# The RMSNorm weight moved from the rows of x to the rows of w_in in a one-core decoder step

## The chip, the cores and the metric

The kernel runs on one core of a Trainium2 chip. The metric is the time of one execution on the device, in microseconds (us). A core has five engines with a queue of their own each: TensorE (PE in the profile, its weight loads PEld) multiplies matrices, VectorE (DVE) and ScalarE (ACT) work element by element, GpSimd (POOL) does so too, only in SBUF, and SyncE (SP) issues transfers. They meet at semaphores alone.

## What is computed

One layer of a hybrid decoder on 1024 prompt rows and 8 sample rows of width 1024. What matters here is its entrance:

```python
def rms_norm(x, g):
    xf = x.astype(F32)
    y = xf * lax.rsqrt(jnp.mean(xf * xf, axis=-1, keepdims=True) + RMS_EPS)
    return (y * g.astype(F32)).astype(x.dtype)

def layer_prompt(x, mem, lw):
    hn = rms_norm(x, g_n)
    fox_qkv, fox_f, nsa_q, nsa_kv, nsa_g, pool_u, mem_q, z = split_projection(
        jnp.einsum('btd,de->bte', hn, w_in))
    ...
    mem_kv = jnp.einsum('bmd,de->bme', mem, w_mkv).reshape(B, N_MEM, 2, H_MEM, HEAD_DIM)
    ...
```

Behind it come four head groups (softmax attention with a forget bias, a sparse attention with three branches, a trailing mean, attention into 256 memory rows), a gate silu(z), the output projection and a last RMSNorm. Since (y * g) @ w_in = y @ (g[:, None] * w_in), the vector g can be multiplied into either side of the projection. The memory rows and `w_mem_kv` have no norm.

## The kernel before

All products are of float32 quality: each operand is split into a high part that TensorE takes exactly and a residual, and a product is three matmuls (`passes`: high x high, high x low, low x high).

**Items.** The rows of x come in blocks of 128, items 0 to 7, item 8 is the sample rows, items 9 and 10 are the memory rows. For an item ScalarE squares and sums the row (`square`, with the root behind it), VectorE takes the reciprocal and multiplies the row by it and by g (`normalise`, into `xn`), TensorE turns the block (`item`, eight transposes into banks 6 and 7), ScalarE writes the high part `hh` (`hi`), and VectorE the residual `hl` (`lo`). For this, g stands in all 128 partitions (`gbc`): ScalarE's queue loads it as one row of 4 KB (`g_row`), TensorE spreads it by two matmuls with a row of ones, VectorE copies the two halves out of PSUM.

**Weight tiles.** `TILES` lists 31 tiles of 128 columns: 0 and 1 memq, 2 foxk, 3 and 4 `w_mem`, 5 foxk, 6 and 7 `w_mem`, 8 the 16 columns of the forget and branch gates, then 9 to 30, all of `w_in`. A tile m is loaded by SP into `WR[:, m % 2]`, split by GpSimd into `WH` and `WL` (`split`: per half of four k-steps, a multiplication by one into WH, rounding it, and a subtraction into WL), and used by TensorE (`project`, `chunk`, `project_half`, `project_chunk`). There are two slots: the split of tile m waits until TensorE has ended tile m - 2, and the load of tile m until the split of m - 2 has ended (`load_w`). TensorE waits for the first half of the split at k-step 0, for the second at k-step 4:

```python
            def weights(m, k):
                if k in (0, 4):
                    pe.wait_ge(s_split, 2 * m + (1 if k == 0 else 2))
```

A tile of x is 72 matmuls (three column groups, eight k-steps, three passes); a tile of the memory rows is 24, with 256 columns.

**Order.** Each engine's program is written out by hand; `STEPS` sets the order of the main pieces on TensorE, VectorE and ScalarE. It begins with items 0, 1, 2, then halves of the projections of tiles 0 and 1 between the items, then tile 2 and so on. GpSimd has an order of its own: the splits of tiles 0 to 9, constants and masks, tiles 10 to 13, mask additions with tile 14 between them, tiles 15 to 22, and directly behind tile 22 the gate spreads of the sparse attention (`gate_spread`, for which TensorE waits in `values` before it turns a unit's sums, L868), then tiles 23 to 30. Pairs of tiles stand in loops (`Fori`) at most places.

**Lines in the profile.** L670: transposes of the items. L676 to L678: the three passes. L1332 and L1335: `square` and the root. L1644 and L1645: `normalise`. L1654: `lo`. L2220 and L2222: the two operations of `split`. L2317: `gate_spread`. L818, L840, L864: scores, turning and values of the attentions.

Of the kernel before, what the change touches and what calls it, by code (L numbers as in the profile page):

```python
# [29 lines left out]
P = 128  # L30
# [206 lines left out]
def build(nc, x_p, x_s, c_fox, c_lf, c_nsa, st_win, st_pool, c_mem, ptab, mem_p, norm_g, w_in, b_f, pe_, w1,  # L237
# [3 lines left out]
    with ExitStack() as ctx:  # L241
# [68 lines left out]
        SLC = sb("SLC", [P, 1])  # L310
        BC = sb("BC", [P, SCB])
# [93 lines left out]
        gbc = OB[:, 6144:7168]  # L405
        g_row, one_row = OB[0:1, 7168:8192], OB[0:1, 8192:8192 + P]
# [19 lines left out]
        def bk(i):  # L426
            return PS[:, i, :]
# [54 lines left out]
        s_gm = sem("s_gm")  # L482
        s_gc = sem("s_gc")
# [7 lines left out]
        s_wcp = sem("s_wcp")  # L491
        s_split = sem("s_split")
# [137 lines left out]
        def _(pe):  # L630
# [592 lines left out]
            for step, n in STEPS:  # L1223
                if step == "item":
                    if n == 0:
                        pe.wait_ge(s_pc, 1)
                        pe.wait_ge(s_gb, 16)
                        for half in range(2):
                            mm(bk(4 + half), one_row, g_row[:, half * 512:(half + 1) * 512], start=True,
                               stop=True).then_inc(s_gm, 1)  # L1230
# [71 lines left out]
        def _(act):  # L1302
# [163 lines left out]
            act.dma_start(g_row, norm_g).then_inc(s_gb, 16)  # L1466
# [149 lines left out]
        def _(dve):  # L1616
# [18 lines left out]
            def normalise(i):  # L1635

                rows = NB if i == 8 else P
                dve.wait_ge(s_std, i + 1)
                dve.wait_ge(s_x[i % 4], 16 * (i // 4 + 1))
                if i == 0:  # L1640
                    dve.wait_ge(s_gc, 2)
                if i >= 2:
                    dve.wait_ge(s_itT, 2 * (i - 1))
                link(v.reciprocal(rms[0:rows, 16 + i:17 + i], rms[0:rows, 16 + i:17 + i]))  # L1644
                v.scalar_tensor_tensor(out=xn[0:rows, i % 2, :], in0=xr[0:rows, i % 4, :],  # L1645
                                       scalar=rms[0:rows, 16 + i:17 + i], in1=gbc[0:rows, :],
                                       op0=ALU.mult, op1=ALU.mult).then_inc(s_xn, 1)
# [216 lines left out]
            for step, n in STEPS:  # L1864
                if step == "item":
                    if n == 0:
                        for half in range(2):
                            dve.wait_ge(s_gm, half + 1)
                            v.tensor_copy(gbc[:, half * 512:(half + 1) * 512], bk(4 + half)).then_inc(s_gc, 1)
                        normalise(0)  # L1870
                    if n == 2:
                        lo(n)
                    if n < 8:
                        normalise(n + 1)
                    if n != 2:
                        lo(n)
# [318 lines left out]
        def _(pool):  # L2195
# [14 lines left out]
            g.memset(one_row, 1.0)  # L2210
# [15 lines left out]
            def split_pair(it):  # L2226
                for s in range(2):
                    used, landed, count = it * 2 + (s - 1), it * 16 + 16, it * 2 + (s + 1)
                    pool.wait_ge(s_proj, used)
                    split(s, landed, WH[:, s, :, :], WL[:, s, :, :], count)  # L2230
# [10 lines left out]
            pool.wait_ge(s_w[0], 80)  # L2241
            g.tensor_tensor(WH[:, 0, :, 0:16], WR[:, 0, :, 0:16], ones[:, :, 0:16], ALU.mult).then_inc(s_wcp, 2)
            pool.wait_ge(s_wcp, 18)
# [435 lines left out]
```

## Time and profile before

| what | value |
|---|---|
| median of 3 runs | 746.2 us (746.0 to 747.57) |
| the profiled execution, its own time | 746.82 us |
| its span, first to last instruction | 745.1 us |
| TensorE busy | 712.2 us (96%), 5652 matmuls |
| VectorE, ScalarE, GpSimd busy | 358.3, 277.6, 193.9 us |
| mean granted TensorE clock | 0.988 |
| first projection starts at | 16.86 us |
| GpSimd's 60 split multiplications and 60 subtractions | 67.0 and 82.7 us |

Busy time is an average over parts of the program with different limits. Whether an engine is late is read from the timeline of a place: each row has a start, a duration, the engine, the line, and in brackets how long the engine stood idle before it and who released it. Matmul ends are modelled, so starts are compared.

### The profile page before, as it was taken

How to read it: one execution, taken by the hardware profiler on the slowest of the kernel's cores; microseconds unless marked ns; L12 is line 12 of the kernel's file. 1: busy time of each engine (PE TensorE's matmuls, PEld its weight loads, DVE VectorE, ACT ScalarE, POOL GpSimd, SP SyncE). 2: the span in 40 equal slices, each digit the busy share in tenths (PEclk: the TensorE clock that was granted, in tenths of full speed). 3: DMA queues.
4: the chain of work that ended last, by engine and by line, in shares of the span. 5: the costliest groups of instructions: out<-in, count | busy, mean ns of one | idle time of the engine just before them, and what ended most of it. 6: DMA issues, size and time to landing. Idle time of an engine off the chain costs nothing.

```text
span 745.1 us, 15135 instructions
## 1 busy us (share of the span) xinstructions
PE 712.2 (96%) x5652; PEld 618.3 (83%) x5652; DVE 358.3 (48%) x765; ACT 277.6 (37%) x637; POOL 193.9 (26%) x246
## 2 busy tenths in 40 slices
PE   4999999998999999999999999999999999999996
PEld 3999868995778999999956777899988888877774
DVE  6723374424772302413467777559542227624343
ACT  6522373323673304311155777602132226312121
POOL 5147550252120420520231122337322220000000
PEclk9999999999999999998999999999999999999999
DMA  8524300442403656140410000003435677587541
GB/s 270 162 59 122 89 1 16 129 128 105 170 2 99 191 139 201 51 115 27 161 26 4 2 2 1 2 21 84 128 103 172 178 218 219 174 273 240 195 127 59
DMA packets 104105, 83.22 MB, mean 112 GB/s; under 512 B 10142, under 2 KB 97645, under 8 KB 103962
## 3 DMA queue, kind: packets, MB, share of 16 engines
q1 hardware_dynamic: 101664, 79.99, 35.4%
q10 hardware_dynamic: 2370, 2.28, 1.0%
q8 instruction: 45, 0.74, 0.4%
q14 instruction: 26, 0.21, 0.1%
HBM read 72.62 MB, written 13.87 MB: 116 GB/s over the span
## 4 chain that ended last, share of the span: by engine, by line
PE 84%; DVE 5%; ACT 4%; issue 3%; SPq 2%; POOL 1%; DMA 1%; DVEq 0%; ACTq 0%; POOLq 0%
PE PS L676 18%; PE PS L678 17%; PE PS L677 17%; PE PS L864 6%; PE PS L818 5%; PE PS L928 5%; PE PS L840 4%; ACT PP L1422 2%; PE PS L1061 1%; DVE PP L1731 1%; PE PS L1156 1%; PE PS L868 1%; SPq L2533 1%; PE PS L809 1%; PE PS L670 1%
## 5 line engine op out<-in xcount | busy, mean ns | idle before, releaser
L676 PE MATMUL PS<-HH,WH 128*128 128x344 f32 (+1 forms) x752 | 257.2, 342 | 3.0 <-DVE HL L1654 1.5
L678 PE MATMUL PS<-HH,WL 128*128 128x344 f32 (+1 forms) x752 | 251.8, 335 | 0.0
L677 PE MATMUL PS<-HL,WH 128*128 128x344 f32 (+1 forms) x752 | 251.7, 335 | 0.0
L676 PEld LDWEIGHTS PS<-HH,WH 128*128 128x128 f32 x752 | 142.8, 190 | 14.0 <-issue 3.9
L678 PEld LDWEIGHTS PS<-HH,WL 128*128 128x128 f32 x752 | 143.0, 190 | 5.8
L677 PEld LDWEIGHTS PS<-HL,WH 128*128 128x128 f32 x752 | 143.0, 190 | 5.5
L2220 POOL TENSOR_TENSOR WH<-WR,onesc 128x512 fp32r<-128x512 f32 x60 | 67.0, 1117 | 287.0 <-PE PS L678 168.1
L2222 POOL TENSOR_TENSOR WL<-WR,WH 128x512 fp32r<-128x512 f32 x60 | 82.7, 1379 | 4.7
L1432 ACT ACTIVATE PP<-PP,stat 128x640 f32<-128x640 f32 (+4 forms) x60 | 53.0, 890 | 13.7 <-DVE stat L1731 13.7
L1323 ACT ACTIVATE AUG<-PS 128x512 f32<-128x512 f32 (+3 forms) x73 | 43.2, 593 | 29.1 <-PE PS L840 29.0
L1786 DVE COPY AUG<-PS 128x512 f32<-128x512 f32 (+2 forms) x64 | 40.3, 643 | 26.1 <-PE PS L840 26.0
L840 PE MATMUL PS<-identr,PR 128*128 128x128 f32 x472 | 49.5, 250 | 2.2 <-DVE AUG L1786 1.2
L864 PEld LDWEIGHTS PS<-AUG,NAT 128*64 128x64 f32 x640 | 35.0, 137 | 18.3 <-issue 12.1
L818 PE MATMUL PS<-AUG 64*128 64x512 f32 (+2 forms) x216 | 45.7, 537 | 4.7 <-DVE stat L1731 2.5
L864 PE MATMUL PS<-AUG,NAT 128*64 128x128 f32 (+1 forms) x640 | 46.1, 289 | 3.1 <-ACT AUG L1323 3.0
L840 PEld LDWEIGHTS PS<-identr,PR 128*128 128x128 f32 x472 | 43.6, 141 | 3.7 <-DVE AUG L1786 1.8
L1323 ACT ACTIVATE NAT<-PS 128x512 f32<-128x512 f32 (+1 forms) x37 | 20.9, 565 | 67.6 <-PE PS L783 29.3
L1600 ACT ACTIVATE WR<-PP 128x1024 f32<-128x1024 f32 x8 | 8.5, 1060 | 82.8 <-DVE PP L2183 82.8
L1731 DVE CUSTOM_DVE_ANT_0 PP<-PS,OB 128x512 f32<-128x512 f32 (+7 forms) x48 | 29.6, 665 | 14.0 <-PE PS L818 13.1
L928 PE MATMUL PS<-OB,PP 128*128 128x161 f32 x256 | 35.5, 300 | 0.0
L928 PEld LDWEIGHTS PS<-OB,PP 128*128 128x128 f32 x256 | 35.2, 189 | 0.1
L2055 DVE COPY NAT<-PS 128x512 f32<-128x512 f32 x16 | 11.1, 692 | 49.2 <-PE PS L1061 49.2
(380 smaller groups left out, 918.6 us busy)
## 6 DMA issues: line engine op xcount, KB each, us to landing
WR<-in_w_in SPq DMA_DIRECT2D x26, 512.0 KB, 5.0
PP<-in_nsa_w SPq DMA_DIRECT2D x16, 512.0 KB, 4.8
OB<-in_x_prompt SPq DMA_DIRECT2D x8, 512.0 KB, 4.9
out<-NAT SPq DMA_DIRECT2D x2, 2048.0 KB, 7.7
PP<-in_cache_fox_kv SPq DMA_DIRECT2D x32, 128.0 KB, 2.2
WR<-in_x_prompt SPq DMA_DIRECT2D x8, 512.0 KB, 5.6
out<-PP SPq DMA_DIRECT2D x8, 512.0 KB, 2.9
out<-in_state_nsa_win SPq DMA_DIRECT2D x1, 4088.0 KB
```

The costliest lines, as they stand in the source:

```text
L676: mm(out, lhs[0], rhs[0], start=(k == 0), stop=False)
L677: mm(out, lhs[0], rhs[1], start=False, stop=False)
L678: return mm(out, lhs[1], rhs[0], start=False, stop=(k == KC - 1))
L818: last = mm(bk(score_bank(u, e) + (skip + c) // 4)[:, at:at + n * P], q[r, i * P:(i + 1) * P], k[e][r, (k0 + c) * P:(k0 + c + n) * P], sta ...
L840: last = tr(bk(turn_bank(u, g))[:, (f - f0) * P:(f - f0 + 1) * P].bitcast(F32R), PPR[:, p0:p0 + P], identr[:, :])
L864: mm(bk(bank)[e * DH:(e + 1) * DH, c], v, p_, start=(b == 0), stop=(b == (1 if what == "mem" else nk - 1)))
L928: last = mm(bk(3 * kind + e)[:, 0:R_ALL + 1], w1s[:, n % 4, jj, e * P:(e + 1) * P], FT[:, j, :], start=(j == 0), stop=(j == NJ - 1))
L1323: return act1(out, in_, ACT.Copy)
L1432: last = act1(PP[:, c:c + nk * P], PP[:, c:c + nk * P], ACT.Exp, bias=stat[:, k:k + 1], scale=-1.0, accum_out=stat[:, 16 + k:17 + k])
L1786: v.tensor_copy(turned_p(u - 1, f, n), bk(turn_bank(u - 1, g))[:, 0:n * P]).then_inc(s_cD, 1)
L2220: g.tensor_tensor(hi_[:, ks, :], WR[:, s, ks, :], ones[:, ks, :], ALU.mult).then_inc(s_wcp, 1)
L2222: g.tensor_tensor(lo_[:, ks, :], WR[:, s, ks, :], hi_[:, ks, :].bitcast(F32), ALU.subtract).then_inc(s_split, 1)
```

## The change

The row of g, its spreading and `gbc` go. g is loaded by ScalarE's queue in two transfers of 512 elements straight into columns of 128 partitions (`norm_gain`, four columns each in unused columns of `rms`): partition p of column k holds element 128k + p, which is the gain of row p of k-step k of every weight tile. `normalise` multiplies a row block by its scale alone. Every tile of `w_in` is multiplied by the gain in `WR`, in place, ahead of its split: GpSimd does it per half inside `split` (with a semaphore wait between the steps), for the gate tile in two small operations; tile 0 is done by VectorE (`first_gains`, between `normalise(1)` and `lo(0)`, after tile 0 has landed), and GpSimd waits for that. The tiles of `w_mem` stay as they are. Since scaled and unscaled tiles alternate there, GpSimd's loops over tiles 2 to 7 are written out.

```diff
-                if i == 0:
-                    dve.wait_ge(s_gc, 2)
...
-                v.scalar_tensor_tensor(out=xn[0:rows, i % 2, :], in0=xr[0:rows, i % 4, :],
-                                       scalar=rms[0:rows, 16 + i:17 + i], in1=gbc[0:rows, :],
-                                       op0=ALU.mult, op1=ALU.mult).then_inc(s_xn, 1)
+                v.tensor_scalar(xn[0:rows, i % 2, :], xr[0:rows, i % 4, :], rms[0:rows, 16 + i:17 + i], None,
+                                ALU.mult).then_inc(s_xn, 1)
+
+            def first_gains():
+
+                dve.wait_ge(s_gb, 32)
+                dve.wait_ge(s_w[0], 16)
+                for half in range(2):
+                    ks = slice(half * 4, half * 4 + 4)
+                    v.tensor_tensor(WR[:, 0, ks, :], WR[:, 0, ks, :],
+                                    norm_gain[half].unsqueeze(2).to_broadcast([P, 4, P]), ALU.mult).then_inc(s_wg0, 1)
...
                     if n == 0:
-                        for half in range(2):
-                            dve.wait_ge(s_gm, half + 1)
-                            v.tensor_copy(gbc[:, half * 512:(half + 1) * 512], bk(4 + half)).then_inc(s_gc, 1)
                         normalise(0)
...
+                    if n == 0:
+                        first_gains()
...
-            act.dma_start(g_row, norm_g).then_inc(s_gb, 16)
+            for half in range(2):
+                act.dma_start(norm_gain[half], norm_g[0][half * 512:(half + 1) * 512]
+                              .rearrange("(k p) -> p k", p=P)).then_inc(s_gb, 16)
...
-            def split(s, landed, hi_, lo_, count):
+            gains = [n_.unsqueeze(2).to_broadcast([P, 4, P]) for n_ in norm_gain]
+
+            def split(s, landed, hi_, lo_, count, scaled=True, first=False):
 
                 pool.wait_ge(s_w[s], landed)
                 for half in range(2):
                     ks = slice(half * 4, half * 4 + 4)
-                    g.tensor_tensor(hi_[:, ks, :], WR[:, s, ks, :], ones[:, ks, :], ALU.mult).then_inc(s_wcp, 1)
-                    pool.wait_ge(s_wcp, count * 2 + (half - 1))
+                    if first:
+                        pool.wait_ge(s_wg0, half + 1)
+                    if scaled:
+                        g.tensor_tensor(WR[:, s, ks, :], WR[:, s, ks, :], gains[half], ALU.mult).then_inc(s_wcp, 1)
+                        pool.wait_ge(s_wcp, count * 4 + (2 * half - 3))
+                    g.tensor_tensor(hi_[:, ks, :], WR[:, s, ks, :], ones[:, ks, :],
+                                    ALU.mult).then_inc(s_wcp, 1 if scaled else 2)
+                    pool.wait_ge(s_wcp, count * 4 + (2 * half - 2))
...
-            for s in range(2):
-                split(s, 16, WH[:, s, :, :], WL[:, s, :, :], s + 1)
-            with pool.Fori(1, 3) as it:
-                split_pair(it)
-            with pool.Fori(3, 4) as it:
-                split_pair(it)
+            pool.wait_ge(s_gb, 32)
+            split(0, 16, WH[:, 0, :, :], WL[:, 0, :, :], 1, scaled=False, first=True)
+            split(1, 16, WH[:, 1, :, :], WL[:, 1, :, :], 2)
+            split_pair(1, (True, False))
+            split_pair(2, (False, True))
+            split_pair(3, (False, False))
```

VectorE's program at the start, before: L1869 is the copy of g out of PSUM, OB holds x and `xn`, HL is the residual.

```order
L1869 COPY OB<-PS 128x512 x2
L1644 RECIPROCAL rms<-rms 128x1
L1645 SCALAR_TENSOR_TENSOR OB<-OB,rms 128x1024
L1644 RECIPROCAL rms<-rms 128x1
L1645 SCALAR_TENSOR_TENSOR OB<-OB,rms 128x1024
L1654 TENSOR_TENSOR HL<-PS,HH 128x4x128 x2
```

The same place of the changed kernel (its lines are numbered anew):

```order
L1638 RECIPROCAL rms<-rms 128x1
L1639 TENSOR_SCALAR OB<-OB,rms 128x1024
L1638 RECIPROCAL rms<-rms 128x1
L1639 TENSOR_SCALAR OB<-OB,rms 128x1024
L1648 TENSOR_TENSOR WR<-WR,rms 128x512 x2
L1656 TENSOR_TENSOR HL<-PS,HH 128x4x128 x2
```

The two copies ahead of the first scaling are gone, and two multiplications of tile 0 stand ahead of the first residuals.

GpSimd's program around tile 22, before: the split's four operations, then the first gate spreads (XT) and the first addition of a gated part (OB).

```order
L2220 TENSOR_TENSOR WH<-WR,onesc 128x512
L2222 TENSOR_TENSOR WL<-WR,WH 128x512
L2220 TENSOR_TENSOR WH<-WR,onesc 128x512
L2222 TENSOR_TENSOR WL<-WR,WH 128x512
L2317 TENSOR_TENSOR XT<-fga,stat 128x128 x2
L2327 TENSOR_TENSOR OB<-OB,XT 128x128
```

The same place of the changed kernel, where `rms` is the gain:

```order
L2225 TENSOR_TENSOR WR<-WR,rms 128x512
L2227 TENSOR_TENSOR WH<-WR,onesc 128x512
L2230 TENSOR_TENSOR WL<-WR,WH 128x512
L2225 TENSOR_TENSOR WR<-WR,rms 128x512
L2227 TENSOR_TENSOR WH<-WR,onesc 128x512
L2230 TENSOR_TENSOR WL<-WR,WH 128x512
L2329 TENSOR_TENSOR XT<-fga,stat 128x128 x2
L2339 TENSOR_TENSOR OB<-OB,XT 128x128
```

Each half has one operation more, and the gate spreads stand behind both.

## Rows read from the trace of the kernel before

**Rows 1.** Page: busy us, share of the span, instructions of each engine.

```profile
PE 712.2 (96%) x5652; PEld 618.3 (83%) x5652; DVE 358.3 (48%) x765; ACT 277.6 (37%) x637; POOL 193.9 (26%) x246
```

**Rows 2.** Waits of TensorE: waiter, awaited, us in total, times, longest us.

```profile
PE PS L670 <- DVE HL L1654: 2.9, 2, 1.9
...
PE PS L868 <- POOL XT L2317: 0.5, 1, 0.5
```

**Rows 3.** Timeline, tile 2: start us, us, engine, line, operation, [idle before, releaser].

```profile
43.99 1.04 POOL L2220 TENSOR_TENSOR WH<-WR,onesc 128x512 fp32r<-128x512 f32 x1 [21.67 <-PE PS L678]
...
47.59 1.29 POOL L2222 TENSOR_TENSOR WL<-WR,WH 128x512 fp32r<-128x512 f32 x1
...
49.30 0.32 PE L676 MATMUL PS<-HH,WH 128*128 128x344 f32 x1
```

**Rows 4.** Timeline, tile 5: end of its split, and the fifth k-step.

```profile
67.66 1.28 POOL L2222 TENSOR_TENSOR WL<-WR,WH 128x512 fp32r<-128x512 f32 x1
...
68.99 0.42 PE L676 MATMUL PS<-HH,WH 128*128 128x344 f32 x1 [0.27 <-POOL WL L2222]
```

**Rows 5.** Timeline, behind tile 22: TensorE and the first gate spread.

```profile
381.81 1.13 PE L818 MATMUL PS<-AUG 64*128 64x512 f32 x4 [1.12 <-ACT AUG L1323]
...
384.03 0.40 POOL L2317 TENSOR_TENSOR XT<-fga,stat 128x128 f32<-128x128 f32 x1
...
384.48 0.28 PE L868 MATMUL PS<-identr,XTR 128*128 128x128 f32 x1 [0.52 <-POOL XT L2317]
...
398.37 0.54 PE L840 MATMUL PS<-identr,PR 128*128 128x128 f32 x4 [0.82 <-DVE AUG L1786]
```

**Rows 6.** Timeline, tile 11: end of its split, and the fifth k-step.

```profile
146.03 1.30 POOL L2222 TENSOR_TENSOR WL<-WR,WH 128x512 fp32r<-128x512 f32 x1
...
150.03 0.32 PE L676 MATMUL PS<-HH,WH 128*128 128x344 f32 x1
```

**Rows 7.** Timeline, the head.

```profile
5.79 0.30 ACT L1335 ACTIVATE rms<-rms,epsc 128x1 f32<-128x1 f32 x1
...
7.37 1.28 DVE L1645 SCALAR_TENSOR_TENSOR OB<-OB,rms 128x1024 f32<-128x1024 f32 x1
...
9.03 1.92 POOL L2220 TENSOR_TENSOR WH<-WR,onesc 128x512 fp32r<-128x512 f32 x1 [6.83 <-DMA WR<-in_w_in]
...
10.12 1.29 DVE L1654 TENSOR_TENSOR HL<-PS,HH 128x512 fp32r<-128x512 f32 x2
...
11.02 1.28 POOL L2222 TENSOR_TENSOR WL<-WR,WH 128x512 fp32r<-128x512 f32 x1
...
11.52 1.86 DVE L1645 SCALAR_TENSOR_TENSOR OB<-OB,rms 128x1024 f32<-128x1024 f32 x1
...
16.86 0.66 PE L676 MATMUL PS<-HH,WH 128*128 128x344 f32 x1 [1.48 <-DVE HL L1654]
```

**Rows 8.** Groups of VectorE by form: count, then busy us, mean ns, idle before.

```profile
L2105 DVE TENSOR_SCALAR OB<-OB,cs 128x513 f32<-128x513 f32 x1 | 0.5, 492 | 0.0
```

**Rows 9.** Transfers: issues, KB each, us from issue to landing; the gate columns.

```profile
WR<-in_w_in SPq DMA_DIRECT2D x1, 48.0 KB, 2.9
...
WR<-in_w_in SPq DMA_DIRECT2D x1, 16.0 KB, 2.2
```

**Rows 10.** Stretches: length, busy us of PE, PEld, DVE, ACT, POOL, granted clock, DMA.

```profile
174.89:178.30 3.41, 1.75 (x8) 0.73 (x10) 2.89 (x7) 1.11 (x4) 3.24 (x3) 1.00 0.00 0
178.31:181.70 3.39, 3.39 (x12) 1.14 (x10) 0.34 (x1) 0.48 (x2) 0.00 (x0) 0.50 0.69 208
380.40:383.80 3.40, 2.28 (x22) 1.18 (x20) 3.32 (x9) 1.78 (x3) 3.24 (x3) 1.00 0.01 4
```

**Rows 11.** Timeline, tile 24: its split's first and last operation, and the fifth k-step.

```profile
506.89 1.66 POOL L2220 TENSOR_TENSOR WH<-WR,onesc 128x512 fp32r<-128x512 f32 x1 [8.75 <-DMA WR<-in_w_in]
...
512.86 2.14 POOL L2222 TENSOR_TENSOR WL<-WR,WH 128x512 fp32r<-128x512 f32 x1
...
518.67 0.32 PE L676 MATMUL PS<-HH,WH 128*128 128x344 f32 x1
```

More of the change, by code:

```diff
@@ L310, in build @@
         SLC = sb("SLC", [P, 1])
+        norm_gain = [rms[:, 9:13], rms[:, 25:29]]
         BC = sb("BC", [P, SCB])
@@ L404, in build @@
         xn = OB[:, 4096:6144].rearrange("p (s c) -> p s c", s=2)
-        gbc = OB[:, 6144:7168]
-        g_row, one_row = OB[0:1, 7168:8192], OB[0:1, 8192:8192 + P]
         def pair_slot(q, nat_=None, pp_=None, vw_=None):
@@ L481, in build @@
         s_gb = sem("s_gb")
-        s_gm = sem("s_gm")
-        s_gc = sem("s_gc")
         s_std = sem("s_std")
@@ L491, in build @@
         s_wcp = sem("s_wcp")
+        s_wg0 = sem("s_wg0")
         s_split = sem("s_split")
@@ L1226, in _ @@
                         pe.wait_ge(s_pc, 1)
-                        pe.wait_ge(s_gb, 16)
-                        for half in range(2):
-                            mm(bk(4 + half), one_row, g_row[:, half * 512:(half + 1) * 512], start=True,
-                               stop=True).then_inc(s_gm, 1)
                     item(n)
@@ L1866, in _ @@
                     if n == 0:
-                        for half in range(2):
-                            dve.wait_ge(s_gm, half + 1)
-                            v.tensor_copy(gbc[:, half * 512:(half + 1) * 512], bk(4 + half)).then_inc(s_gc, 1)
                         normalise(0)
@@ L2209, in _ @@
             g.memset(epsc[:, :], EPS)
-            g.memset(one_row, 1.0)
             g.memset(onesc[:, :], 1.0).then_inc(s_pc, 1)
             ones = onesc[:, 0:1].unsqueeze(2).to_broadcast([P, KC, P])
-            def split(s, landed, hi_, lo_, count):
+            gains = [n_.unsqueeze(2).to_broadcast([P, 4, P]) for n_ in norm_gain]
+            def split(s, landed, hi_, lo_, count, scaled=True, first=False):
                 pool.wait_ge(s_w[s], landed)
@@ L2224, in split, with split_pair @@
                     pool.wait_ge(s_split, count * 2 + (half - 1))
-            def split_pair(it):
+            def split_pair(it, scaled=(True, True)):
                 for s in range(2):
@@ L2229, in split_pair @@
                     pool.wait_ge(s_proj, used)
-                    split(s, landed, WH[:, s, :, :], WL[:, s, :, :], count)
+                    split(s, landed, WH[:, s, :, :], WL[:, s, :, :], count, scaled[s])
             pool.wait_ge(s_pc, 1)
-            for s in range(2):
-                split(s, 16, WH[:, s, :, :], WL[:, s, :, :], s + 1)
-            with pool.Fori(1, 3) as it:
-                split_pair(it)
-            with pool.Fori(3, 4) as it:
-                split_pair(it)
+            pool.wait_ge(s_gb, 32)
[4 more added lines that the diff above has]
+            split_pair(3, (False, False))
             pool.wait_ge(s_wg, 16)
@@ L2241, in _ @@
             pool.wait_ge(s_w[0], 80)
+            for half in range(2):
+                ks = slice(half * 4, half * 4 + 4)
+                g.tensor_tensor(WR[:, 0, ks, 0:16], WR[:, 0, ks, 0:16], gains[half][:, :, 0:16], ALU.mult).then_inc(s_wcp, 1)
+            pool.wait_ge(s_wcp, 34)
             g.tensor_tensor(WH[:, 0, :, 0:16], WR[:, 0, :, 0:16], ones[:, :, 0:16], ALU.mult).then_inc(s_wcp, 2)
-            pool.wait_ge(s_wcp, 18)
+            pool.wait_ge(s_wcp, 36)
             g.tensor_tensor(WL[:, 0, :, 0:16], WR[:, 0, :, 0:16], WH[:, 0, :, 0:16].bitcast(F32), ALU.subtract).then_inc(s_split, 2)
```

## The prediction

> **What bounds the kernel now.** I began with the page's list of engines: TensorE is busy for 712.2 of 745.1 us, GpSimd for 193.9 [rows 1]. By this average TensorE is the bound and GpSimd has time to spare; it does not say whether that time is spare where the change spends it. So the second view was the list of what TensorE waits for [rows 2]: in the head it waits for VectorE, and for GpSimd in the gate spread, 0.5 us. The third view was the timeline of GpSimd beside TensorE. For each weight tile I read when the second half of its split ended and when TensorE began the fifth k-step, the first that needs it. Two scaled tiles have next to nothing to spare: tile 2, 0.4 us [rows 3], and tile 5, none, since TensorE waits 0.27 us for it already [rows 4]. A wait of that length means that GpSimd finished just then; whatever is put ahead of that finish lengthens it one for one. Behind the split of tile 22 GpSimd goes straight on to the first gate spread, for which TensorE also waits [rows 5]. Of the other scaled tiles the tightest is tile 11, with 2.7 us [rows 6].
>
> **The head (0 to 16.86 us).** TensorE's first projection starts at 16.86 us, behind VectorE's residuals of row block 2 [rows 7]. Before, the chain begins with the norm vector's load, two matmuls and two copies, and only then comes the first normalisation, at 7.37. Without them it waits for its own scale alone: ScalarE's root ends at 6.09, the reciprocal takes 0.2, so it can start near 6.3, about 1.0 us sooner. It is also shorter: the nearest row, a multiplication by one scalar over 513 columns, takes 492 ns [rows 8], against 1.28 us for 1024 columns with two tensors, so about 0.75 us. But the gain does not travel. VectorE's next new work, the two multiplications of tile 0 by the gain, needs tile 0's weights, and those are there at 9.03 us, where GpSimd takes them up. Two such operations (the pair of residuals, of the same width, takes 1.29 us) end at 10.3, so the residuals of block 0 start at 10.3 instead of 10.12. Next comes the scaling of block 2: before, 1.86 us from 11.52, because GpSimd's subtraction of 11.02 to 12.30 was running. If it runs unhindered now, it ends near 12.5 and the residuals of block 1 start 0.85 us sooner; if it still stands behind a GpSimd operation, it ends near 13.4 as before and nothing is won.
>
> The Trainium skill, SBUF — State Buffer, section "SBUF: two separate sides", says that VectorE and GpSimd share a port pair that one of them holds for a whole instruction, and it counts a one-tensor VectorE operation in a two-port mode among those that take it. That speaks against this part of the change: by it the head gives nothing, against 0.85 us by the shorter duration alone. The 1.86 us row agrees for two tensors; no row here shows a one-tensor operation beside GpSimd.
>
> The gain now comes as 1024 pieces of 4 bytes in two transfers instead of one row. The nearest rows are the gate columns, 1024 pieces of 16 and of 48 bytes, which land in 2.2 and 2.9 us [rows 9]; so the gain is there by about 4.5 us, long before 9.03. What it takes from the x and weight loads beside it is not shown: 0 to 0.7 us (the difference of those two rows). I take -0.2 for the head, near its blocked end, because the 1.86 us row is the only one of this place; the ends are -0.85 and +0.7.
>
> **GpSimd's multiplication.** Each half of a scaled tile gets one more operation. The nearest row multiplies 128x512 by a broadcast one: 1.04 us [rows 3], and 0.08 to the next start; 1.12 a half, 2.24 a tile. The other end is the subtraction of two full tensors, 1.29 us: 1.37 and 2.74.
>
> Tile 2: its split cannot begin before TensorE ends tile 0, whose buffers it takes, so it starts at 43.99 as now. Its second half ends at 47.59 + 1.29 + 2.24 = 51.12; with the 0.05 us from end to start that tile 5 shows (68.94 to 68.99 [rows 4]) TensorE starts at 51.17 instead of 49.30: **+1.87 us**.
>
> Tile 5: GpSimd starts it directly behind tile 4, whose start hangs on TensorE's end of tile 2, so everything shifts alike. TensorE waits for its second half already: the full **+2.24 us**, in two pieces (about 1.0 before the first k-step, the rest before the fifth).
>
> Tile 22 and the first gate spread: the split begins when TensorE ends tile 20 and runs 2.24 us longer; behind it in GpSimd's queue stand the spreads. TensorE, which goes on at 384.48 now, goes on at 386.72 [rows 5]. What is late next is all behind that matmul: the turning of the next unit, its scores, VectorE's maxima. A later wait of TensorE for VectorE (0.82 us at 398.37) may take some back; I take about half of it, so **+1.8 us**, with 1.4 and 2.24 as ends.
>
> Clock: there TensorE stands still for 1.12 and then 2.75 us (383.97 to 386.72). The nearest row is the stretch 174.89 to 178.30, where TensorE was busy for 1.75 of 3.41 us: the granted clock of the stretch behind it is 0.50, the 1.2 GHz level [rows 10]. With 2.28 busy of 3.40, as at the gate spread before, it stays at 1.00. The new wait takes more from the 2.28 than lies between it and the 1.75, so I expect a fall. A stretch of 3.4 us at half the clock leaves 1.7 us of work undone, the most it can cost; part lies beside waits that exist anyway: **+1.0 us**.
>
> Tile 24: its operations run beside VectorE's sums; a subtraction of 1.29 us takes 2.14 [rows 11]. Four operations take 506.89 to 515.00, 2.03 each; six would end at 519.1, where TensorE wants the half at 518.67. VectorE's own work thins out by then: **+0.3 us**, between 0 and 1.1.
>
> Edits at nothing: the other scaled tiles (2.24 us or, at the high end, 2.74, against 2.7 and more to spare); the gate tile's two small multiplications, an eighth of a tile's columns each way, hidden under tile 7's matmuls; the loads that SP issues behind a later split end, 2.24 us later each, whose data lie 5 us or more ahead of use; GpSimd's loops written out.
>
> **Sum.** 1.87 + 2.24 + 1.8 + 1.0 + 0.3 - 0.2 = +7.0 us. The profiled execution took 746.82 us (span 745.1), so 753.8 by its own time; against the median of the three runs, 746.2, it is **753.2 us**.
>
> **Rivals.** First, the clock doesn't fall at the gate spread: the sum without that term, +6.0, is 752.2 us. For it: 1.12 and 0.52 us of waiting leave it at 1.00 there now.
>
> Second, it falls at tiles 2 and 5 too, where TensorE then stands for about 1.7 us at a time: 7.0 + 2 x 1.3 = 9.6, so 755.8 us. Against it: dense matmuls stand on both sides there, while the stretch at 174.89 holds 8 matmuls in all.
>
> Third, faster: the head gains all that its rows hold, 1.0 (no vector load) + 0.5 (shorter first scaling) + 1.1 (1.86 to 0.75), 2.6 us, because tile 0 lands early enough. With a cost of c for a half on GpSimd, tiles 2, 5 and 22 add 6c - 0.8 (2 x 0.4 us of spare or given back), which breaks even at c = 0.57: GpSimd's multiplication would have to take half of its nearest row. At c = 0.4 the time is 746.2 + 1.6 - 2.6 = 745.2 us. Against it: 1.04 us in every undisturbed row of that shape, and tile 0's arrival at 9.03. Between this and the forecast lies no effect at all, if the head pays for the waits.
>
> **How the numbers follow.** Forecast 0.53, first rival 0.28, second 0.12, third 0.03, about nothing 0.04. The range leaves out the third, the no-effect case and most of the second, and takes in the bounds: low, 1.87 + 2.24 + 1.4 - 0.85 = 4.7, 750.9; high, with 2.74 a tile (+1.5), the head at +0.7, tile 24 at 1.1 and the gate spread at 2.24, 7.0 + 1.5 + 0.9 + 0.8 + 0.4 = 10.6, 756.8, where all high ends would have to meet. So 750.4 (half a microsecond under the low end, for the runs' own spread) to 755.9. A measurement of this kernel tells some 0.2% (1.5 us) from no change: faster by more 0.03, within 0.04, slower 0.93.
>
> **What would show it.** Right: in the timeline after, three places where TensorE waits for GpSimd, near 51, 71 and 388 us, about 1.7, 1.0 + 1.7 and 2.7 us long; a multiplication on WR of about 1.04 us ahead of every split half of a scaled tile; a first projection between 16.0 and 17.5 us; the granted clock at 0.50 for a stretch behind 388. Wrong: no waits at tiles 2 and 5, a first projection at 15 us or sooner, or new waits of TensorE for loads.

## The result, and the profile after

The changed kernel takes 756.07 us in the median (755.53 to 759.46), beside 746.1 us for the kernel before in the same comparison: a ratio of 1.013, 95% interval 1.0103 to 1.0158, so 9.7 us more on 746.2. A second comparison gave 756.67 against 747.08, ratio 1.0133 (1.011 to 1.0157). The forecast was 753.2, in a range of 750.4 to 755.9: the direction is right, the size about 3 us too small, and the first median stands 0.2 us over the upper end. The profiled execution took 755.79 us, with a span of 754.1 against 745.1.

The page's list of engines (busy us, share of the span, instructions), to be read beside [rows 1]:

```profile
PE 710.7 (94%) x5648; PEld 618.6 (82%) x5648; DVE 362.9 (48%) x765; ACT 277.6 (37%) x637; POOL 249.0 (33%) x297
```

The waits of TensorE (waiter, awaited, us in total, times, longest), beside [rows 2]:

```profile
PE PS L668 <- DVE HL L1656: 5.9, 2, 4.3
PE PS L674 <- POOL WL L2230: 4.0, 3, 1.4
...
PE PS L866 <- POOL XT L2329: 2.7, 1, 2.7
```

TensorE's work is the same. GpSimd has 55 us more of it and is still idle for two thirds of the span, yet TensorE now waits for it three times in the projections (4.0 us, where the list before has one wait of 0.3 us) and 2.7 us at the gate spread. Its waits for VectorE's residuals in the head went from 2.9 to 5.9 us.

The timelines, each row with its start, its length, and in brackets the idle time before it and what ended that. First the weight tiles, against [rows 3, 4]:

```profile
45.50 1.04 POOL L2225 TENSOR_TENSOR WR<-WR,rms 128x512 f32<-128x512 f32 x1 [20.46 <-PE PS L676]
...
52.66 0.42 PE L674 MATMUL PS<-HH,WH 128*128 128x344 f32 x1 [1.36 <-POOL WL L2230]
...
71.30 0.40 PE L674 MATMUL PS<-HH,WH 128*128 128x344 f32 x1 [1.31 <-POOL WL L2230]
74.79 0.42 PE L674 MATMUL PS<-HH,WH 128*128 128x344 f32 x1 [1.36 <-POOL WL L2230]
```

GpSimd starts tile 2 at 45.50 instead of 43.99, since tile 0 ended 1.51 us later. The fifth k-step of tile 2 begins 3.36 us later than before, so 1.85 of that is the multiplication; that of tile 5 begins 5.80 later, another 2.44. The two together cost 4.29 us, counted from GpSimd's start of tile 2.

The gate spread, against [rows 5]:

```profile
387.79 1.13 PE L816 MATMUL PS<-AUG 64*128 64x512 f32 x4 [1.12 <-ACT AUG L1317]
...
392.23 0.76 POOL L2329 TENSOR_TENSOR XT<-fga,stat 128x128 f32<-128x128 f32 x2
...
392.69 0.28 PE L866 MATMUL PS<-identr,XTR 128*128 128x128 f32 x1 [2.74 <-POOL XT L2329]
```

The matmul ahead of the wait is 5.98 us late, the one behind it 8.21; by the end of tile 21's projection 7.70 us are left. The place costs 1.72.

The head, against [rows 7]:

```profile
2.87 1.37 SPq L2367 DMA_DIRECT2D OB<-in_x_prompt  x1
4.29 1.71 SPq L2380 DMA_DIRECT2D WR<-in_w_in  x1
...
6.40 0.75 DVE L1639 TENSOR_SCALAR OB<-OB,rms 128x1024 f32<-128x1024 f32 x1
...
7.41 1.06 ACT L1326 ACTIVATE NAT<-OB 128x1024 f32<-128x1024 f32 x1 [1.25 <-DMA OB<-in_x_prompt]
...
10.83 1.29 DVE L1648 TENSOR_TENSOR WR<-WR,rms 128x512 f32<-128x512 f32 x2 [0.95 <-DMA WR<-in_w_in]
12.04 1.28 DVE L1656 TENSOR_TENSOR HL<-PS,HH 128x512 fp32r<-128x512 f32 x2
...
13.10 1.28 POOL L2230 TENSOR_TENSOR WL<-WR,WH 128x512 fp32r<-128x512 f32 x1
...
13.43 1.50 DVE L1639 TENSOR_SCALAR OB<-OB,rms 128x1024 f32<-128x1024 f32 x1
...
18.41 0.66 PE L674 MATMUL PS<-HH,WH 128*128 128x344 f32 x1 [1.48 <-DVE HL L1656]
```

Here is what the prediction did not have: tile 0's weights are there at 10.8 us instead of 9.03, the second block of x rows 1.4 us later, and the first projection starts 1.55 us late. The transfers of the first 14 us (KB each, median us from issue to landing) say where:

```profile
OB<-in_x_prompt SPq DMA_DIRECT2D x6, 512.0 KB, 6.7
WR<-in_w_in SPq DMA_DIRECT2D x2, 512.0 KB, 9.0
...
rms<-in_norm_g ACTq DMA_DIRECT2D x2, 2.0 KB, 6.6
```

The same view of the kernel before:

```profile
OB<-in_x_prompt SPq DMA_DIRECT2D x7, 512.0 KB, 5.3
WR<-in_w_in SPq DMA_DIRECT2D x2, 512.0 KB, 7.6
```

Each of the gain's two transfers, 2 KB in pieces of 4 bytes, needs 6.6 us.

Last, TensorE's granted clock: stretches with their length, busy us of PE, PEld, DVE, ACT, POOL, the granted clock and DMA; the gate spread's wait with what follows, and a place near the end:

```profile
389.95:393.36 3.41, 0.67 (x8) 0.68 (x9) 1.20 (x6) 2.51 (x9) 2.88 (x4) 1.00 0.01 2
393.36:396.78 3.42, 3.42 (x35) 2.34 (x35) 2.71 (x8) 1.89 (x4) 0.85 (x2) 1.00 0.01 2
623.60:627.00 3.40, 3.40 (x100) 3.00 (x99) 1.23 (x1) 0.46 (x1) 0.00 (x0) 1.00 1.15 279
627.00:630.40 3.40, 3.40 (x14) 3.38 (x14) 3.21 (x9) 1.47 (x2) 0.00 (x0) 0.50 0.51 136
```

And the same place of the kernel before:

```profile
619.40:622.80 3.40, 3.40 (x23) 3.38 (x24) 3.27 (x9) 1.47 (x2) 0.00 (x0) 1.00 0.53 139
```

Behind the gate spread the clock stayed at 2.4 GHz (1.00). It was at 1.2 GHz (0.50) at 627.0 us instead, in the last weight tile, where before it was at 1.00; that tile ends 9.20 us late after one that ended 7.68 late, so this stretch cost 1.5 us. So the span's 9.0 us are 1.55 (head), 4.29 (tiles 2 and 5), 1.72 (gate spread), 1.5 (627 us), 9.1 in all, with a few tenths gained and lost elsewhere.

### The profile page after: what moved, and what is told of

The parts are those of the page before. It is cut to its first block, busy times and chain, and to the rows that moved or that the text cites. A ratio compares the mean times of both kernels' runs of the same rounds, so it can differ in the third digit from the quotient of the medians.

```text
span 754.1 us, 15225 instructions
## 1 busy us (share of the span) xinstructions
PE 710.7 (94%) x5648; PEld 618.6 (82%) x5648; DVE 362.9 (48%) x765; ACT 277.6 (37%) x637; POOL 249.0 (33%) x297
## 4 chain that ended last, share of the span: by engine, by line
PE 85%; DVE 4%; ACT 3%; POOL 3%; issue 2%; DMA 2%; SPq 1%; POOLq 0%; DVEq 0%; ACTq 0%
PE PS L674 18%; PE PS L676 17%; PE PS L675 17%; PE PS L862 6%; PE PS L816 5%; PE PS L926 5%; PE PS L838 4%; PE PS L1059 2%; ACT PP L1416 2%; DVE PP L1733 1%; PE PS L1154 1%; PE PS L866 1%; POOL WL L2230 1%; DMA WR<-in_w_in 1%; PE PS L807 1%
## 5 line engine op out<-in xcount | busy, mean ns | idle before, releaser
L2225 POOL TENSOR_TENSOR WR<-WR,rms 128x512 f32<-128x512 f32 x50 | 54.6, 1092 | 220.0 <-PE PS L676 130.6
```

The source lines that it names most:

```text
L2225: g.tensor_tensor(WR[:, s, ks, :], WR[:, s, ks, :], gains[half], ALU.mult).then_inc(s_wcp, 1)
```

## Experiments

The theory that the runs test: three waits for GpSimd (6 us), a head that is late because the gain's 4-byte pieces hold the loads back (1.5 us), and the clock. The rivals: VectorE's two operations on tile 0 make the head late wherever the loads land; the multiplications cost through the port that GpSimd shares with VectorE, not through their place; the added work makes the clock fall near the end.

Single executions of one kernel scatter by some microseconds, and most of that goes with the mean granted clock: the kernel before took 742.1 us at a mean clock of 0.997 and 750.8 at 0.984, over 67 executions. One straight line through all executions below, with a level of its own for each kernel, falls by 0.53 us for each 0.001 and leaves 0.95 us of scatter. "Level" is each kernel's time on that line at a clock of 0.990, less that of the kernel before (747.3); it is good to about 0.3 us for ten executions and 0.5 for four. The 67 executions of the kernel before were taken in three groups, which stand at 747.6, 747.0 and 747.2 on this line, so a few tenths can belong to the group.

| kernel | median us | ratio in its comparison (95%) | executions | mean clock | level us |
|---|---|---|---|---|---|
| before | 747.39 | | 67 | 0.9905 | 0 |
| changed | 756.22 | 1.0133 (1.011 to 1.0157) | 10 | 0.9857 | +7.3 |
| e1 loads alone | 747.71 | 1.002 (0.9998 to 1.0043) | 10 | 0.9892 | +0.4 |
| e2 ones on GpSimd | 753.68 | 1.0093 (1.0061 to 1.0125) | 6 | 0.9895 | +6.1 |
| e3 x side alone | 746.07 | 0.9984 (0.9961 to 1.0007) | 10 | 0.9899 | -1.3 |
| e4 early gain | 750.48 | 1.0052 (1.0033 to 1.0071) | 10 | 0.9921 | +3.8 |
| e5 gain by rows | 752.96 | 1.0098 (1.0064 to 1.0133) | 4 | 0.9885 | +5.5 |
| e6 tile 0 on GpSimd | 755.63 | 1.0133 (1.0104 to 1.0162) | 4 | 0.9852 | +6.2 |
| e7 all mended | 747.51 | 1.0008 (0.9991 to 1.0026) | 12 | 0.9908 | +0.6 |
| e9 tile 5 on ScalarE | 747.12 | 1.001 (0.9986 to 1.0033) | 12 | 0.9890 | -0.2 |
| e10 tile 22 alone | 749.95 | 1.0028 (1.0003 to 1.0054) | 12 | 0.9892 | +1.9 |

**e1: the loads alone.** The kernel before, with

```
             act.dma_start(g_row, norm_g).then_inc(s_gb, 16)
+            for half in range(2):
+                act.dma_start(norm_gain[half], norm_g[0][half * 512:(half + 1) * 512]
+                              .rearrange("(k p) -> p k", p=P)).then_inc(s_gx, 16)
```

> The kernel before with one thing added: the gain's two column loads (1024 pieces of 4 bytes) from the changed kernel, issued by ScalarE behind the row load that is there. Nobody reads them or waits for them. Theory A (the pieces delay the x rows and tile 0's weights, and that is the head's loss): second row block's square at 7.3 instead of 6.0 us, tile 0 taken up by GpSimd at 10.8 instead of 9.03, the first projection at 18.3 instead of 16.86, time 1.5 us over before (747.6). Rival B (the head's loss is VectorE's order: two operations on tile 0 stand ahead of the first residuals): the head as before, 16.9, time 746.1. Nothing else moves by either.

Measured: tile 0 taken up at 10.35, the first projection at 17.31, level +0.4. From the timeline, GpSimd's row and TensorE's:

```profile
10.35 1.04 POOL L2225 TENSOR_TENSOR WH<-WR,onesc 128x512 fp32r<-128x512 f32 x1 [8.16 <-DMA WR<-in_w_in]
...
17.31 0.66 PE L678 MATMUL PS<-HH,WH 128*128 128x344 f32 x1 [1.48 <-DVE HL L1659]
```

Neither expectation holds. The pieces do hold tile 0 back, by 1.3 us (here they are issued 0.55 us later than in the changed kernel), but where nobody on the chain waits for tile 0 only 0.45 us of that comes out.

**e2: the multiplications alone.** The kernel before with GpSimd's program of the changed kernel and a column of ones:

```
+            gains = [ones[:, 0:4, :], ones[:, 4:8, :]]
...
+                    if scaled:
+                        g.tensor_tensor(WR[:, s, ks, :], WR[:, s, ks, :], gains[half], ALU.mult).then_inc(s_wcp, 1)
```

> The kernel before with GpSimd's program of the changed kernel, but multiplying by a column of ones: the same multiplications in the same places (tile 0 has none), no column loads, nothing changed on VectorE, ScalarE and TensorE. Theory A: the head as before (first projection at 16.9); TensorE waits for GpSimd at tiles 2, 5 and in the gate spread, +1.85, +2.3 and +1.8, so 5.9 us over before: 752.0. Rival C (the fall of the clock near 627 us is made by the added multiplications and not by where the kernel's end falls): the granted clock is 0.50 for a stretch near 625 too, and the time is 753.5.

Measured: the first projection at 16.65, the waits as in the changed kernel (two of their rows below, from the timeline), level +6.1 for an expected 5.9.

```profile
51.05 0.42 PE L676 MATMUL PS<-HH,WH 128*128 128x344 f32 x1 [1.37 <-POOL WL L2228]
...
391.05 0.28 PE L868 MATMUL PS<-identr,XTR 128*128 128x128 f32 x1 [2.73 <-POOL XT L2326]
```

So these 6 us come from GpSimd's multiplications: no load and no other engine's program was changed. This profile too has a stretch of 0.50 near the end, at 625.7 us, as rival C has it; the next kernel takes that reading away.

**e3: the x side alone.** The changed kernel without gain loads, without VectorE's operations on tile 0, and with GpSimd's program of before.

```
-                    if n == 0:
-                        first_gains()
```

> The changed kernel without the weight's part: x rows are only scaled by their root mean square, the gain is neither loaded nor multiplied in (this part of the computation is left out). It leaves the gain that the removed operations bring. Theory A: the first scaling starts near 6.3 and takes 0.75 us, so x side and residuals are done sooner, but tile 0's split sets the pace of GpSimd and of VectorE beside it: first projection between 15.5 and 16.3, time 0.6 to 1.4 us under before, 745.1 (middle). Rival (the prediction's third rival: the head gives all that its rows hold): first projection at 14.3, 743.5. Rival (nothing: the port of GpSimd and the weights' arrival hide it): 16.9, 746.1.

Measured: the first projection at 15.68, level -1.3: inside the expectation, and the most that the removed operations can give. In its profile TensorE is 1.18 us ahead of the kernel before at 16.9 us, but only 0.57 ahead from 22 us on, so a part of what the head gains can be lost again right behind it. From the timeline, the scaling that runs beside GpSimd, and the first projection:

```profile
10.48 1.39 DVE L1636 TENSOR_SCALAR OB<-OB,rms 128x1024 f32<-128x1024 f32 x1
...
15.68 0.65 PE L674 MATMUL PS<-HH,WH 128*128 128x344 f32 x1 [1.48 <-DVE HL L1652]
```

And the stretch in the last weight tile, columns as above:

```profile
618.80:622.20 3.40, 3.40 (x14) 3.40 (x13) 2.16 (x8) 1.29 (x5) 0.00 (x0) 0.50 0.52 146
```

With no multiplication anywhere, the clock is at 0.50 in the last weight tile all the same. Rival C falls.

**e4: multiplying ahead of the wait.** The changed kernel, with GpSimd's multiplications moved up:

```
+                if scaled and not done:
+                    gain(s, landed)
+                else:
+                    pool.wait_ge(s_w[s], landed)
+                if used is not None:
+                    pool.wait_ge(s_proj, used)
                 for half in range(2):
...
-                    if scaled:
-                        g.tensor_tensor(WR[:, s, ks, :], WR[:, s, ks, :], gains[half], ALU.mult).then_inc(s_wcp, 1)
...
+            gain(1, 48)
+            split(0, 48, WH[:, 0, :, :], WL[:, 0, :, :], 5, False, used=3, ahead=2)
```

> The changed kernel with one move: GpSimd multiplies both halves of a tile by the gain before it waits for TensorE to free the split's buffers, and tile 5 ahead of tile 4's wait. Same operations, same loads, same head. Theory A (the three stalls are the multiplications' 2.24 us a tile standing between the freed buffer and the split): waits of TensorE for GpSimd at 49 to 52, 70 to 75 and 390 us fall to those of before (0.4 or less), and 1.85 + 2.3 + 1.8 us come off: 750.1, with the fall of the clock near the end (1.45 us) still there; without it 748.7. Rival D (the multiplications cost by holding the port against VectorE, wherever they stand): less than half comes off, 753 or more.

Measured: level +3.8, so half of the 7.3 goes. At tile 2 TensorE no longer waits for GpSimd, and at the gate spread the wait is 0.51 us as before. But the stall of tile 5 stays: TensorE's delay grows from 1.47 to 3.21 us over tile 4 and to 3.91 over tile 5, as the timeline has it:

```profile
60.96 2.04 POOL L2222 TENSOR_TENSOR WR<-WR,rms 128x512 f32<-128x512 f32 x2 [5.62 <-DMA WR<-in_w_in]
...
65.51 0.36 PE L674 MATMUL PS<-MR,WH 128*128 128x256 f32 x1 [0.55 <-POOL WL L2241]
67.95 0.38 PE L674 MATMUL PS<-MR,WH 128*128 128x256 f32 x1 [0.80 <-POOL WL L2241]
70.51 0.39 PE L674 MATMUL PS<-HH,WH 128*128 128x344 f32 x1 [0.77 <-POOL WL L2241]
```

The idle time ahead of tile 5's multiplication ends with its load: the weights are there only at 60.9 us, when TensorE has just freed the buffers for tile 4. Rival D (the port) falls at tiles 2 and 22, where the same operations stand elsewhere and cost nothing; its time, 753 or more, is not reached.

**e5: the gain in 8 pieces.** The changed kernel, with

```
-            for half in range(2):
-                act.dma_start(norm_gain[half], norm_g[0][half * 512:(half + 1) * 512]
-                              .rearrange("(k p) -> p k", p=P)).then_inc(s_gb, 16)
+            act.dma_start(g_rows, norm_g[0].rearrange("(k p) -> k p", p=P)).then_inc(s_gb, 16)
...
+                        mm(bk(4)[:, 0:KC], g_rows, ident[0:KC, 0:KC], start=True, stop=True).then_inc(s_gm, 1)
```

> The changed kernel with the gain loaded as 8 pieces of 512 bytes and turned by one small matmul on TensorE, copied by VectorE to where GpSimd and VectorE read it; all else as in the changed kernel. Theory (the 1024 pieces of 4 bytes hold back the x rows and tile 0's weights; VectorE's two operations on tile 0 stand ahead of the first residuals, so the weights' late landing reaches the first projection): weights of tile 0 there at 9.1 instead of 10.8 us, first projection at 16.7 instead of 18.41, 1.7 us under the changed kernel run beside it. Rival (the two operations on VectorE cost it wherever the weights land): first projection at 18 or later, under 0.5 us.

Measured: level 1.8 us under the changed kernel (+5.5 against +7.3), and in the timeline

```profile
8.95 1.29 DVE L1651 TENSOR_TENSOR WR<-WR,rms 128x512 f32<-128x512 f32 x2 [0.57 <-DMA WR<-in_w_in]
10.16 1.28 DVE L1659 TENSOR_TENSOR HL<-PS,HH 128x512 fp32r<-128x512 f32 x2
...
16.52 0.66 PE L677 MATMUL PS<-HH,WH 128*128 128x344 f32 x1 [1.47 <-DVE HL L1659]
```

The weights are there at 8.9, the first projection starts at 16.52: 1.89 us sooner. The loads in 4-byte pieces make the head late. VectorE's two operations behind timely weights leave it 0.34 us ahead of the kernel before; what they cost all the same is read under e7.

This profile also has a wait that the changed kernel's has not, at tile 11:

```profile
153.06 0.43 PE L677 MATMUL PS<-HH,WH 128*128 128x344 f32 x1 [0.75 <-POOL WL L2236]
```

The clock did not fall near 130 us here, TensorE came to tile 11 sooner, and GpSimd's longer split was late.

**e6: tile 0 on GpSimd, the pieces kept.** The changed kernel without `first_gains`, and

```
-            split(0, 16, WH[:, 0, :, :], WL[:, 0, :, :], 1, scaled=False, first=True)
+            split(0, 16, WH[:, 0, :, :], WL[:, 0, :, :], 1)
```

> The changed kernel with tile 0 multiplied by GpSimd like the other tiles, and not by VectorE; the loads in 1024 pieces stay. Theory as above: weights of tile 0 still land at 10.8, but the first residuals no longer stand behind them (at 10.9 instead of 12.04); x rows stay late, so the first projection goes to 17.3, as where the loads alone were added to the kernel before (17.31): 1.1 us under the changed kernel run beside it. Rival (the late x rows alone set the pace): 18.2, 0.2 us.

Measured: residuals of block 0 at 10.80, the first projection at 17.62, 0.8 us sooner than in the changed kernel; level 1.1 us under it. From the timeline:

```profile
10.80 1.29 DVE L1647 TENSOR_TENSOR HL<-PS,HH 128x512 fp32r<-128x512 f32 x2 [0.96 <-ACT HH L1317]
...
17.62 0.66 PE L674 MATMUL PS<-HH,WH 128*128 128x344 f32 x1 [1.48 <-DVE HL L1647]
```

So 0.8 us of the loss came through VectorE's queue, where the residuals stood behind the two operations on tile 0. What is left, 0.76 us over before, stands beside the late x rows, as 0.45 us do in e1.

**e7: all of it mended.** Gain as in e5, tile 0 as in e6, GpSimd's order as in e4, and tile 5 on VectorE:

```
                     take(n)
+                    if n == 2:
+                        dve.wait_ge(s_w[1], 48)
+                        for half in range(2):
...
+                            v.tensor_tensor(WR[:, 1, ks, :], WR[:, 1, ks, :],
...
```

> The changed kernel with all of it: gain as 8 pieces and one small matmul, tile 0 on GpSimd, GpSimd's multiplications ahead of its wait for freed buffers, and tile 5's, whose weights land too late for that, on VectorE behind its copies of tile 2's results. Theory: no wait of TensorE for GpSimd beyond those of the kernel before; the first projection at 15.8, as where the weight's part was left out (15.68); so the time is 1.0 us under the kernel before at an equal mean clock, 0.2 under to 1.8 under in the measurement. Rival (the multiplications cost by holding GpSimd's and VectorE's shared port): 1 us or more over the kernel before.

Measured: the first projection at 15.69 as expected, but a level of +0.6 and no difference in the time. From the timeline, the first projection and the new waits:

```profile
15.69 0.66 PE L677 MATMUL PS<-HH,WH 128*128 128x344 f32 x1 [1.48 <-DVE HL L1650]
...
61.74 2.17 DVE L1884 TENSOR_TENSOR WR<-WR,rms 128x512 f32<-128x512 f32 x2
...
63.48 1.33 POOL L2240 TENSOR_TENSOR WH<-WR,onesc 128x512 fp32r<-128x512 f32 x1 [0.72 <-DVE WR L1884]
...
66.11 0.34 PE L774 MATMUL PS<-identr,AUGR 128*128 128x128 f32 x2 [0.99 <-issue]
...
142.37 2.04 POOL L2224 TENSOR_TENSOR WR<-WR,rms 128x512 f32<-128x512 f32 x2 [32.94 <-DMA WR<-in_w_in]
```

VectorE's operations hold its own copies back and GpSimd too; TensorE waits 0.99 us (the profile names no releaser; with these operations off VectorE, in e9, 0.43 us are left of it), and of the 1.29 us by which tile 4 was ahead 0.24 are left behind tile 5. The last row is tile 11: its multiplication cannot move ahead of anything, since GpSimd waits there for the load; tile 11 gives back 0.7 us more. The waits went from one engine's queue to the next.

With this kernel the head can be read as a square, by the start of the first projection in us:

| | tile 0 on VectorE | tile 0 on GpSimd |
|---|---|---|
| gain in pieces of 4 bytes | 18.41 (changed) | 17.62 (e6) |
| gain in 8 pieces | 16.52 (e5) | 15.69 (e7) |

The small pieces cost 1.89 and 1.93 us, VectorE's two operations 0.79 and 0.83, whether the weights are late or not. With neither (e3) it is 15.68, so GpSimd's work on tile 0 costs the head nothing. The changed kernel's head is thus 1.18 us gained by the removed operations, 0.8 lost to VectorE's order and 1.9 to the pieces. The corner of e7 is not a pure one, since its other order on GpSimd also shifts where VectorE's scaling of block 2 meets GpSimd (0.96 us long instead of 1.50 in e5). And a single head can be off by more than these 0.8 us (with the head of the kernel before, e10 starts at 18.21); the reading rests on both differences coming out twice, and on the weights, which take 9.0 to 9.3 us to land in the four profiles with the pieces ahead of them (changed, e4, e6, e8) and 7.0 to 7.7 in the seven without pieces.

**e8: the changed kernel again**, as it is.

> The changed kernel as it is, beside the three others and on their chip. Theory: 9.0 us over the kernel before at an equal mean granted clock; the time of single executions goes with that clock by 0.5 us for each 0.001, as it does over 27 executions of the kernel before, and the stretches of 0.50 lie at other places than in the first profile.

Measured: 756.67 us, with the clock of the ten executions as in the table. Its profile has the fall that the prediction expected at the gate spread. The timeline:

```profile
393.23 0.37 PE L866 MATMUL PS<-identr,XTR 128*128 128x128 f32 x1 [2.74 <-POOL XT L2329]
```

The stretches around it:

```profile
389.20:392.60 3.40, 1.29 (x18) 0.85 (x16) 2.48 (x9) 2.80 (x8) 3.24 (x3) 1.00 0.03 9
392.64:399.46 6.82, 6.23 (x37) 4.28 (x37) 2.36 (x8) 2.70 (x8) 1.67 (x5) 0.50 0.01 2
```

From tile 20 to tile 21 this execution loses 4.30 us on the kernel before, the other profile of the same kernel 1.72 (and e2, e5 and e6 1.7 to 1.8): the fall costs 2.6. The expectation of 9.0 us at an equal clock was too high; the level is 7.3.

**e9: tile 5 on ScalarE.** e7, with two moves:

```
+                        for k in range(KC):
+                            last = act1(WR[:, 1, k, :], WR[:, 1, k, :], ACT.Copy,
+                                        scale=norm_gain[k // 4][:, k % 4:k % 4 + 1])
...
+            load_w(11)
...
-            load_w(11)
             load_w(12)
```

> The kernel with all of it mended, with two moves more: tile 5 is multiplied by ScalarE (8 copies with a column as scale, behind ScalarE's copies of tile 2's results) and not by VectorE, and SP issues tile 11's load ahead of the cache and log-forget transfers. Theory (what ate the head's 1.2 us there was VectorE's 2.2 us on tile 5, for which TensorE then waited 0.99 us at 65 us, and tile 11, for whose half TensorE waited 0.5 us because its load came late): both waits go, TensorE ends tile 5 and tile 12 1.2 us before the kernel before; at an equal mean clock the time is 1.0 us under the kernel before. Rival (ScalarE's copies are late then and TensorE waits for those instead): the end of tile 5 as there, 0.2 us ahead, and the time as the kernel before, within 0.4 us.

Measured: the first projection at 15.79, 1.07 us ahead of before; behind tile 5 0.72 are left, and TensorE's wait for GpSimd at tile 11 is gone. Level -0.2, the time not to be told from the kernel before. TensorE's wait for ScalarE there is 0.43 us:

```profile
61.49 2.44 ACT L1484 ACTIVATE WR<-WR,rms 128x128 f32<-128x128 f32 x8
...
65.91 0.36 PE L774 MATMUL PS<-identr,AUGR 128*128 128x128 f32 x2 [0.43 <-ACT AUG L1322]
```

So the theory does not hold: of its 1.2 us 0.72 are left behind tile 5 and 0.11 behind tile 12, and in time neither its 1.0 nor any gain is shown. No version that was run beats the kernel before measurably.

**e10: tile 22 alone.** The kernel before with the multiplication by ones in that tile only:

```
-            split(0, 16 * 12, WH[:, 0, :, :], WL[:, 0, :, :], 23)
+            split(0, 16 * 12, WH[:, 0, :, :], WL[:, 0, :, :], 23, scaled=True)
```

> The kernel before with one multiplication by ones added in each half of tile 22's split on GpSimd, and nothing else: the wait at the gate spread alone. Theory: TensorE goes on 2.2 us later there (wait 2.7 instead of 0.5 us) and 1.7 us later at the end of tile 21; at an equal mean clock the time is 1.7 us over the kernel before. For the clock: if this wait alone makes the clock fall behind it in part of the executions, the mean granted clock over the executions lies under 0.9885 (0.9907 over 44 of the kernel before) and the time 2.7 us over; if it does so only together with the other waits, the mean clock is 0.990 or more and the time 1.7 us over.

Measured: wait 2.74 us, level +1.9. The mean clock, 0.9892, lies between the two bounds set, so it decides nothing; the profile does in part, since it has the fall with this wait alone. The timeline, and then the stretch at 0.50, which begins inside the wait:

```profile
386.09 0.37 PE L868 MATMUL PS<-identr,XTR 128*128 128x128 f32 x1 [2.74 <-POOL XT L2322]
```

```profile
385.30:392.10 6.80, 6.01 (x35) 4.06 (x36) 2.27 (x7) 2.89 (x9) 1.86 (x5) 0.50 0.01 2
```

As in the changed kernel, GpSimd's loops over tiles 2 to 7 are written out here, and TensorE loses only 0.25 us there: that edit is not where the time goes.

Over all profiles, the clock was at 0.50 at and behind the gate spread in two of the six with the 2.7 us wait (e8, e10; not the first profile of the changed kernel, e2, e5, e6), and in none of the six without it.

## Why the prediction was right, and where it was not

- **Tile 2** (+1.87): 1.85. **Tile 5** (+2.24): 2.44. The step "a wait of that length means that GpSimd finished just then; whatever is put ahead of that finish lengthens it one for one" holds, and the duration from the nearest row, 1.04 us, came out as 1.04.
- **Gate spread** (+1.8, from 2.24 less what is taken back): the wait is 2.74 for a forecast of 2.7, and 1.72 us are left. The taker named, the wait for VectorE of 0.82 us at 398.37, was not it: the changed kernel still has 0.81 there. The half microsecond is gone sooner, within the 8 us behind the gate spread.
- **Clock** (+1.0 behind the gate spread): right as a mechanism, wrong as a certainty. The step that failed is reading one row [rows 10] as a rule: with the same wait of 2.74 us the clock fell in two profiles and stayed at 1.00 in four. Where it falls, it is at 0.50 for 6.8 us (392.64 to 399.46 in e8) and costs 2.6 us, more than the 1.7 that the prediction calls the most, for it counted on 3.4 us. Over ten executions the changed kernel's mean clock is 0.9857 against 0.9905; at 0.53 us for 0.001 that is 2.5 us. The size to forecast was this mean, not a stretch in one profile.
- **Tile 24** (+0.3): nothing. The split is ready 0.28 us ahead of the fifth k-step, and TensorE's delay is 7.70 us on both sides of the tile.
- **The other scaled tiles** (0): nothing in the changed kernel's profiles. But tile 11's 2.7 us to spare hung on where TensorE stood: in e5, where the clock did not fall near 130 us, TensorE waits 0.75 us there.
- **The head** (-0.2): +1.55 in the profile. The step that failed is "what it takes from the x and weight loads beside it is not shown: 0 to 0.7 us". It took 1.4 us from the second block of x rows and 1.8 from tile 0, and the square under e7 puts it at 1.9 us at the first projection. The gain itself, said to be there by 4.5 us from the gate columns' 2.2 and 2.9 us [rows 9], needed 6.6 us from issue: those rows are of transfers with little beside them, and this one landed among the 3.8 MB that the first 14 us move. The rest of the step was right, which e5 shows: with weights at 8.95 the first projection starts at 16.52, 0.34 ahead of before for a forecast of 0.2, and the scaling beside GpSimd takes 1.50 us, the blocked end. The removed operations give 1.2 us (e3), and VectorE's two operations take 0.8 of that.
- On that end the Trainium skill, SBUF — State Buffer, section "SBUF: two separate sides", is borne out: the one-tensor operation takes 0.75 us alone and 1.39 to 1.50 where it meets a running GpSimd operation early, and it ends 0.55 us behind that operation's end each time (14.93 behind 14.38 in the changed kernel, 11.87 behind 11.32 in e3, 11.56 behind 11.01 in e7, where it met it late and took 0.96).
- **The sum.** Waits and head as measured are 1.55 + 4.29 + 1.72 = 7.6, and the level at an equal clock is +7.3; the lower mean clock adds some 2.5. Forecast were 5.7 (and 0.3 for tile 24) and 1.0. The two mis-sized terms are the head, by 1.75, and the clock, by 1.5.
- **The rivals.** The first (no fall, 752.2) describes the first profile but not the mean. The second (falls at tiles 2 and 5) did not come; its 755.8 us lie inside the range all the same, so the time alone would not have told it apart. The third (faster, through a head that gains 2.6) has its bound from e3: the removed operations give 1.2 us at the first projection, less than half of its 2.6.

Left open: why the ten executions of the changed kernel, and the four of e6, have a mean clock of 0.985 to 0.986, while e2 and e5 with the same three waits have 0.9885 to 0.9895. The waits alone do not account for it.

## What to carry to other kernels

Ask of every added operation what stands ahead of it and behind it at that spot in its engine's queue, not how busy the engine is: an engine idle for two thirds of the time cost 6 us at three places, and 3.5 of them went when the same operations were put ahead of a wait. Price a load by its number of pieces and by what is in flight beside it, and keep an engine's chain work ahead of operations that are not on the chain: on VectorE two of them cost the head 0.8 us with timely weights as with late ones. If moving work from one engine to the next only moves the wait (GpSimd, VectorE, ScalarE at tile 5), the stage is full.

## What the runs showed of the hardware

- 1024 pieces of 4 bytes (4 KB in all) took 6.6 us to land and made the loads beside them 1.4 us slower in the median, from 5.3 to 6.7 us for x rows and from 7.6 to 9.0 for weights; SP's own issues stretched from 0.70 us to 1.37 and 1.71. In all four profiles with these pieces ahead of them the weights took 9.0 to 9.3 us, in the seven without them 7.0 to 7.7. As 8 pieces of 512 bytes the same gain cost nothing that shows (7.5 to 7.6).
- The mean granted clock differs from execution to execution of one kernel, 0.984 to 0.997 over the 67 of the kernel before, and carries most of its spread: 0.53 us for each 0.001.
- The clock fell to 1.2 GHz at 627.0 us behind a stretch in which the profile has TensorE busy for 3.40 of 3.40 us, and did not fall at the same place of the kernel before. With one and the same wait of 2.74 us at the gate spread it fell in two profiles of six.
- A VectorE scaling that met a GpSimd operation ended 0.55 us behind that operation's end, at whatever point it had met it (1.50, 1.39 and 0.96 us long, against 0.75 alone).
- The head scatters too: with the same head, the first projection began at 16.86 (before), 16.65 (e2) and 18.21 us (e10). In e10 SP's first three issues took 2.14 us instead of 1.46, and a scaling met GpSimd that had missed it before.
